# Laying out the weights of an eight-core decoder kernel as one run per partition

## The diff under test

The host lays the weights out anew before the launch. `packed_b` writes each of the 44 units of the second half as a block of 128 x 4096 floats, `packed_a` and `packed_qk` each unit of the first half as a block of 128 x 2048 or 128 x 1024, and the `lr` weights become 128 x 128. The loads then read one block, 16 KB, 8 KB, 4 KB or 512 B in one run per partition. What lies in SBUF afterwards is the same in every byte, and the instructions of the five engines, their order and their waits are the same.

```diff
+def by_rows(w):
+    return w.reshape(-1, P, w.shape[1]).transpose(1, 0, 2)
+
+def packed_a(w_in, w_out):
+    w, o = by_rows(w_in), by_rows(w_out)
+    units = []
+    for h in range(GH):
+        units += [w[:, KHALF * u:KHALF * (u + 1), c + h * DV:c + (h + 1) * DV] for c in (VCOL, ZCOL) for u in range(2)]
+        units += [o[:, 4 * h + 2 * u:4 * h + 2 * u + 2] for u in range(2)]
+    return [u.reshape(P, UE) for u in units]
...
+def packed_b(b_w_in, wk0, w_kv, b_w_out):
+    w_b, w_s, o_b, wk_e = by_rows(b_w_in), by_rows(w_kv), by_rows(b_w_out), by_rows(wk0)
+    units = []
+    for u in range(UNITS):
...
+            unit = w_b[:, :, col:col + 512]
...
+        units.append(unit.reshape(P, 2 * UE))
+    return units
...
-        def half_unit(col, u):
-            return (w_a[:, KHALF * u:KHALF * (u + 1), col:col + DV], KHALF, DV, G_A + KHALF * u)
+        def half_unit(h, kind, u):
+            return (w_first[6 * h + kind + u], KHALF, DV, G_A + KHALF * u)
...
-                sp.dma_start(unit_view(raw[slot], unit), unit[0]).then_inc(raw_full[slot], 16)
+                sp.dma_start(raw[slot][:, 0:unit[1] * unit[2]], unit[0]).then_inc(raw_full[slot], 16)
...
-                    sp.dma_start(raw_lr[:, :, :], w_a[:, :, LRCOL:LRCOL + RANK]).then_inc(lr_in, 16)
+                    sp.dma_start(raw_lr[:, :, :], w_lr).then_inc(lr_in, 16)
...
-                sp.dma_start(slot_view(u), big_unit(u)).then_inc(w_in[PLACE[u]], 16)
+                sp.dma_start(ring[PLACE[u]], w_second[u]).then_inc(w_in[PLACE[u]], 16)
```

More of the change, by code:

```diff
@@ L232, in staged, with packed_qk, trunk @@
     return n % 2, STAGED[n - 2][1:] if n >= 2 else None
-def trunk(nc, x, a_w_in, w_gate_up, a_w_out, wk0, w_kv, b_w_in, b_w_out, gains, final_norm, consts, core_consts, out):
+def by_rows(w):
[7 more added lines that the diff above has]
+    return [u.reshape(P, UE) for u in units]
+A_V, A_Z, A_OUT = 0, 2, 4
+def packed_qk(w_in):
+    w = by_rows(w_in)
+    return [w[:, :, (h + i * GH) * P:(h + i * GH + 1) * P].reshape(P, KC * P) for h in range(GH) for i in range(2)]
+def packed_b(b_w_in, wk0, w_kv, b_w_out):
+    w_b, w_s, o_b, wk_e = by_rows(b_w_in), by_rows(w_kv), by_rows(b_w_out), by_rows(wk0)
+    units = []
+    for u in range(UNITS):
+        s, i = u - u % 4, u % 4
+        pair_col = 512 * (i // 2) + (DI // 2) * (i % 2)
+        if s in (U_Q0, U_Q1, U_Q2, U_Z):
+            col = DI * {U_Q0: 0, U_Q1: 1, U_Q2: 2, U_Z: GROUPS}[s] + pair_col
+            unit = w_b[:, :, col:col + 512]
+        elif s == U_WK:
+            unit = wk_e[:, :, 256 * i:256 * (i + 1)]
+        elif s == U_OUT:
+            h = (0, HH, 4, HH + 4)[i]
+            unit = o_b[:, h:h + 4, :]
+        else:
+            col = DI * {U_K1: 1, U_K2: 2, U_V0: GROUPS, U_V1: GROUPS + 1, U_V2: GROUPS + 2}[s]
+            col += 512 * i if s in (U_K1, U_V1) else pair_col
+            unit = w_s[:, :, col:col + 512]
+        units.append(unit.reshape(P, 2 * UE))
+    return units
+def trunk(nc, x, w_lr, w_gate_up, w_qk, w_first, w_second, gains, final_norm, consts, core_consts, out):
     ctx = ExitStack()
@@ L392, in trunk @@
             sem(n) for n in ("x2_done", "ss_done", "root", "xf_done", "y_done", "out_done"))
[L394 to L398, removed]
-        def half_unit(col, u):
-            return (w_a[:, KHALF * u:KHALF * (u + 1), col:col + DV], KHALF, DV, G_A + KHALF * u)
+        def half_unit(h, kind, u):
+            return (w_first[6 * h + kind + u], KHALF, DV, G_A + KHALF * u)
         def qk_a(h, i):
-            return (w_a[:, :, h * P + i * GH * P:h * P + i * GH * P + P], KC, P, G_A)
+            return (w_qk[2 * h + i], KC, P, G_A)
         def out_unit(h, u):
-            return (o_a[:, 4 * h + 2 * u:4 * h + 2 * u + 2, :], 2, DM, G_OUT + 2 * u)
+            return (w_first[6 * h + A_OUT + u], 2, DM, G_OUT + 2 * u)
         def v_a(h, u):
-            return half_unit(VCOL + h * DV, u)
+            return half_unit(h, A_V, u)
         def head_units(h, last):
-            units = [v_a(h, 0), v_a(h, 1), half_unit(ZCOL + h * DV, 0), half_unit(ZCOL + h * DV, 1)]
+            units = [v_a(h, 0), v_a(h, 1), half_unit(h, A_Z, 0), half_unit(h, A_Z, 1)]
             units += [out_unit(h - 1, 1)] if last else [qk_a(h + 1, 0), qk_a(h + 1, 1)]
@@ L427, in turns @@
                 body(h, Span(after(B_HEAD, HEAD, h), SHORT if h == GH - 2 else HEAD))
[L430 to L443, removed]
         def low_view(u):
@@ L1879 @@
     shared = {n: np.ascontiguousarray(v) for n, v in dict(
-        x=x[0], a_w_in=a_w_in[0], w_gate_up=np.concatenate([a_w_gate_up[0], a_b_gate[0:1]], 0), a_w_out=a_w_out[0],
-        wk0=np.asarray(w_kv)[:, 0:DI].T, w_kv=w_kv, b_w_in=b_w_in[0], b_w_out=b_w_out[0],
+        x=x[0], w_lr=by_rows(np.asarray(a_w_in[0])[:, LRCOL:LRCOL + RANK]),
+        w_gate_up=np.concatenate([a_w_gate_up[0], a_b_gate[0:1]], 0),
+        w_qk=np.stack(packed_qk(np.asarray(a_w_in[0]))),
+        w_first=np.stack(packed_a(np.asarray(a_w_in[0]), np.asarray(a_w_out[0]))),
+        w_second=np.stack(packed_b(np.asarray(b_w_in[0]), np.asarray(w_kv)[:, 0:DI].T, np.asarray(w_kv), np.asarray(b_w_out[0]))),
         gains=np.concatenate([np.asarray(g).reshape(-1, P).T for g in (a_norm[0], kv_norm, b_norm[0], a_g_out[0])], 1),
```

## The program it belongs to

```python
proj = h @ w_in                    # layer 1: 1024 x 5136: q, k, v, z, lr
q, k, v, z, lr = jnp.split(proj, [GLA_DK, 2 * GLA_DK, ...], axis=-1)
...                                # chunked gated linear attention, norm, silu(z)
x = x + o @ w_out                  # 2048 x 1024
kv = (rmsnorm(x, kv_norm) @ w_kv).reshape(B, S, 2, N_GROUPS, DIL_HEADS, DIL_HEAD_DIM)   # 1024 x 12288
...
proj = h @ w_in                    # layer 2: 1024 x 8192: three groups of queries, z
...                                # three windowed softmax attentions, merged by their lse
x = x + (o * silu(z)) @ w_out      # 2048 x 1024
return rmsnorm(x, final_norm)
```

## Baseline

| | |
|---|---|
| three runs, us | 738.38, 744.78, 749.09; median 744.78 |
| profiled execution, slowest core (core 0), span | 746.6 us; its own time is not listed beside its span |
| spans of the eight cores | 720.7 to 746.6 us |
| TensorE / VectorE / ScalarE / GpSimd busy | 688.1 / 357.5 / 261.3 / 45.9 us |
| DMA packets, bytes | 69372, 126.54 MB, mean 170 GB/s |

### One profiled run, no edit

One profiled execution on the slowest core, in us unless ns is written; L12 is line 12 of the kernel. 1 busy time (PEld: TensorE's weight loads), 2 busy tenths in 40 slices (PEclk: granted clock), 3 DMA queues, 4 the chain that ended last, 5 costly groups with the idle time before them and its releaser, 6 DMA issues.

```text
span 746.6 us, 9021 instructions; the slowest of 8 cores (720.7 to 746.6 us)
## 1 busy us (share of the span) xinstructions
PE 688.1 (92%) x3586; PEld 499.6 (67%) x3586; DVE 357.5 (48%) x817; ACT 261.3 (35%) x486; POOL 45.9 (6%) x62
## 2 busy tenths in 40 slices
PE   4899999999999999999999489995959999999785
PEld 3688888888888888888886245552417736569561
DVE  3777277672776737855685221221125348522001
ACT  5555353253532535442424223332134424322000
POOL 0041001310013100320000000000000000000000
PEclk9999999999999999999999889998858878888989
DMA  7331143311333113331399989999998999855592
GB/s 212 114 111 31 28 145 130 112 29 30 119 107 113 30 28 119 108 113 57 79 215 250 273 242 279 232 272 275 277 314 235 283 283 309 288 161 183 153 341 98
DMA packets 69372, 126.54 MB, mean 170 GB/s; under 512 B 2609, under 2 KB 19121, under 8 KB 69330
## 3 DMA queue, kind: packets, MB, share of 16 engines
q1 hardware_dynamic: 69330, 125.97, 56.3%
HBM read 125.70 MB, written 0.26 MB: 169 GB/s over the span
## 4 chain that ended last, share of the span: by engine, by line
PE 77%; DMA 19%; ACT 1%; DVE 1%; issue 1%; SPq 0%; ACTq 0%; DVEq 0%
PE PJ L1359 44%; PE PJ L1588 9%; PE AT L1359 8%; DMA arena<-in_b_w_in 8%; DMA wstore<-in_w_kv 5%; DMA arena_f<-in_b_w_in 4%; PE AT L1472 3%; PE PJ L1596 2%; DMA arena<-in_b_w_out 2%; PE PJ L1649 2%; PE PJ L1807 1%; PE AT L1495 1%; DMA x<-in_x 1%; PE AT L1416 1%; PE PJ L1657 1%
## 5 line engine op out<-in xcount | busy, mean ns | idle before, releaser
L1359 PE MATMUL PJ<-wstore_r,hT_hi 128*128 128x512 f32 x512 | 159.9, 393 | 0.0
L1359 PEld LDWEIGHTS PJ<-wstore_r,hT_hi 128*128 128x128 f32 x512 | 94.6, 188 | 19.0
L567 ACT ACTIVATE wstore_r<-wstore,gain 128x128 fp32r<-128x128 f32 (+2 forms) x144 | 78.0, 618 | 68.6 <-PE PJ L1359 68.6
L1359 PE MATMUL PJ<-wstore_r,hT_lo 128*128 128x512 f32 x256 | 99.9, 390 | 0.0
L1359 PE MATMUL PJ<-wstore_r,arena_r 128*128 128x512 f32 x400 | 97.2, 397 | 0.0
L878 DVE SCALAR_TENSOR_TENSOR wstore_r<-wstore,gain,wstore_r 128x128 fp32r<-128x128 f32 (+2 forms) x144 | 87.8, 669 | 16.4 <-ACT wstore_r L567 16.3
L1588 PE MATMUL PJ<-arena,arena_f 128*64 128x512 f32 x208 | 87.0, 678 | 4.4 <-DMA wstore<-in_w_kv 4.4
L1588 PE MATMUL PJ<-wstore,arena_f 128*64 128x512 f32 x144 | 79.2, 705 | 10.1 <-DMA arena<-in_b_w_in 10.1
L1359 PEld LDWEIGHTS PJ<-wstore_r,arena_r 128*128 128x128 f32 x400 | 75.7, 190 | 17.6 <-DVE x L967 0.2
L1359 PEld LDWEIGHTS PJ<-wstore_r,hT_lo 128*128 128x128 f32 x256 | 48.0, 188 | 10.3
L967 DVE TENSOR_TENSOR x<-PJ,x 128x512 f32<-128x512 f32 x64 | 42.8, 687 | 23.6 <-PE PJ L1359 23.3
(11 more groups left out here) (232 smaller groups left out, 996.3 us busy)
## 6 DMA issues: line engine op xcount, KB each, us to landing
arena<-in_w_kv SPq DMA_DIRECT2D x11, 2048.0 KB, 22.4
wstore<-in_w_kv SPq DMA_DIRECT2D x9, 2048.0 KB, 25.3
wstore<-in_a_w_in SPq DMA_DIRECT2D x16, 1024.0 KB, 6.4
arena<-in_b_w_in SPq DMA_DIRECT2D x8, 2048.0 KB, 28.6
wstore<-in_b_w_in SPq DMA_DIRECT2D x6, 2048.0 KB, 25.2
wstore<-in_a_w_out SPq DMA_DIRECT2D x8, 1024.0 KB, 6.0
arena<-in_b_w_out SPq DMA_DIRECT2D x3, 2048.0 KB, 21.7
wstore<-in_a_w_in SPq DMA_DIRECT2D x8, 512.0 KB, 4.6
```

The lines of the kernel that those rows point to most:

```text
L567: ins = nc.scalar.activation(dst[:, j, :], src[:, j, :], ACT.Copy, scale=gain[:, unit[3] + j:unit[3] + j + 1])
L1359: ins = nc.tensor.matmul(out_ap, stat_[a], mov[b], start=start and i == 0, stop=stop and i == 2)
```

## On the chip

Change in run time: -7.1%.

The changed kernel takes **691.42 us** (689.67 to 722.71, four runs) against 744.05 before (738.38 to 749.09, four runs); the ratio is **0.929**, 95% interval 0.922 to 0.937. The forecast was 698 us, with a range of 678 to 730.

A forecast was written before the change was run, and what follows sets the result against it. The second half was held bound by queued weight loads, 7.9 us each against TensorE's 7.0. On core 0, 746.6 - 39.2 (waits) - 11.4 (half clock) + 2 (remaining waits) = 698.0 us, range 678 to 730.

The forecast's parts named there:

- The waits: TensorE's waits for DMAs after 390 us on core 0, 39.2 us, were taken off the time.
- The replay: The 44 second-half loads replayed by the program's rules: core 0 ends at 738.8 with 8.0 us a load, 708.1 with 6.0.
- Which half: The second half's 44 loads give the gain; the first half's start was counted between 0 and 1 us, taken as 0.
- The clock after a wait: After each TensorE wait the clock is 0.50 for some microseconds; six stretches on core 0 cost 11.4 us, taken off.
- The 0.81: Core 0's clock at about 0.8 from 521 to 684 us, explained by no wait; the 698 us forecast kept it.
- the rival without it: No core has the stretch at 0.81, so core 5's number holds for all: 680 us, chance 0.16.
- The rival in which they spread from 404 us to the end: The 0.81 clock holds from 404 us to the end, costing about 30 us: 727 us, chance 0.15.
- The last waits: Waits remaining at the kernel's end, chiefly before the products at L1800: 2 us added to the sum.
- The hand calculation: Last wait, before L1800: load issued at 696.71 is wanted 8.7 us after issue, and 8.0 is just enough.
- The price of a piece: Second-half packets cost 30 ns fixed plus 36.6 ns per KB; larger pieces save the fixed part; 6.0 us a load taken.
- The slow rival: Packed 16 KB runs at power-of-two steps make the sixteen engines collide in memory: about 775 us, chance 0.07.
- The signs: Packets to 14000 or less, DMA share below 0.85, `w_kv` loads below 14 us, late waits under 5 us, no 0.50 from 440 to 700.

The follow-up runs named there:

- third group: Changed kernel with each partition's 16 KB cut into pieces with 256 B gaps: 4 of 4 KB took 711.28 us, 16 of 1 KB took 726.4 us.
- first group: Against the kernel before: only the second half packed, 700.27 us; changed kernel with 2 KB pieces and 256 B gaps, 705.95 us.
- second chip: The changed kernel repeated unchanged on another chip: 696.54 us, ratio 0.943 to the kernel before.
- padded: The kernel before, nothing packed, with 1024 unused columns added to the rows of `b_w_in` and `w_kv`: 713.1 us, ratio 0.952.
- second trace: Profile of the changed kernel's unchanged repeat on another chip: 696.54 us, ratio 0.943 to the kernel before.

## Afterwards

### Why the prediction was right, and where it was wrong

The time, 691.42 us, lies in the stated range and 7 us under the forecast. That it is so near is in part luck. Core 0, for which the sum was made, took 684.8 us and not 698. The sum kept some 19 us of lowered clock that were gone, and put the waits 3 us and the clock after them 3 us too low. The slowest core was another, with longer waits.

**The waits: right.** The kernel was bound by a queue of 7.7 to 7.9 us a unit, and TensorE's 39.2 us of waits for it fell to 4.8 on core 0 and left 10.6 on core 3, the slowest. The time follows the pace through the layouts of each chip. The replay had the size of it too low: from 6.5 to 7.1 us a unit it gave 3.7 us, while the kernel took 15.1 us more from 6.52 to 7.21 (third group) and 5.7 us more from 6.36 to 6.68 (first group). The replay left out the clock after a wait, and it kept TensorE's durations from a trace with a lowered clock, which made its appetite too small (see the signs below).

**Which half: right.** The first half packed alone gives 1.001, and the second alone is 0.7 us above both.

**The clock after a wait: right, but not all of it.** With the waits most stretches at 0.50 went too. The part of core 0's 61.8 us (746.6 to 684.8) that is not waits (39.2 to 4.8) is 27.4 us, and TensorE's busy time fell by 26.9 (688.1 to 661.2). The prediction put 11.4 on the stretches at 0.50. Two stretches after the last waits remain on core 0, with 6.9 us of work, half of it lost, so they gave 8 back.

**The 0.81: the outcome was a rival's.** The rest of those 27.4 us, some 19, fits the stretch from 521 to 684 us, which no core had in the profile after. The forecast of 698 assumed it; the rival without it said 680, from core 5, and core 5 took 682.3. The slowest core came out at 689.2. On the second chip core 0 had four stretches of some 15 us at 0.81 or 0.82 between 512 and 607 us, and the changed kernel took 696.54. So the same layout runs with and without them. The rival in which they spread from 404 us to the end came on neither chip. What sets them stays open; no run here varied it alone.

**The last waits: the term was too small.** I left 2 us for what remained, and on core 3 10.6 remained, 8.7 of them at the end. Those 8.6 us more are nearly the 9 us between 680 and 689.2, though 680 was worked out on another core, and a stretch at 0.50 counts too. The hand calculation took the load issued at 696.71 as alone in the queue and gave it 8.0 us from issue to landing. Now it takes 10.51 us to its use, and the four output units after it land in line behind one another, the last after 17.85 us from its issue. I had looked only at waits that existed before. Issuing these five loads earlier returned 7.1 us.

**The price of a piece: wrong, by four times, and with it the reason for the gain.** The prediction said that the fixed 30 ns of a packet is what larger pieces save. Of the 1.4 us a unit that were saved (7.73 to 6.32), the place of the pieces gave 1.0 (7.73 to 6.73, padded) and their size 0.4. The line of 30 ns a packet came from three windows that differed in matrix and step as well as in piece size. With the place held the same, 8, 32, 64 and 128 packets on each engine give 6.33, 6.52, 6.68 and 7.21 us a unit: (6.68 - 6.33) / 56 = 6 ns and (7.21 - 6.33) / 120 = 7 ns a packet. And a packet of 16 KB took 788 ns and not the line's 630. The 6.0 us that I took instead of the line's 5.0 was near the 6.32 measured, because it leaned on a window's rate and not on the line: the right size for the wrong reason. The Trainium skill's figure for the stack, in "HBM Reference", section "Specifications (TRN2)", of about 358 GB/s a core with both streaming, would be 5.9 us. The 334 GB/s that core 3 carried over 132.6 us is 7% below it.

**The slow rival: the slowness exists, on the other side of the change.** I feared that regular steps make the engines collide in the packed layout. The old `b_w_in` was slow by its steps and the packed layout isn't. That it is a collision in memory is an inference; the runs show the rate alone. The two windows of the earlier trace rows, 216 GB/s for `b_w_in` and 310 for `w_kv`, had shown it, and I read it as a hint against the change when it was the main argument for it. The Trainium skill, "DMA: Bandwidth & Descriptors", section "Latency and other measured facts", says of copies between tensors in HBM that row pitches at large powers of two lose up to half the rate and that 4 KB of padding restores it. The runs agree in kind for loads: 1 MiB from partition to partition took 9.25 us a unit, with 4 KB more 6.51. I cited the page as siding with the change and gave it no term in the sum.

**The signs: four missed.** Packets and SyncE's issues came out as said. The DMA share between 400 and 640 us did not fall below 0.85: it is 0.98 on core 0 up to 521 us and 0.87 from there. I had held TensorE's appetite at 7.0 us a unit; without 0.50 and 0.81 it is (559.07 - 420.97 - 1.1) / 22 = 6.2 us on core 3, by the first products of the sixth and of the 28th unit:

```profile
420.97 0.59 PE L1613 MATMUL PJ<-arena_f 128*64 128x512 f32 x1
...
559.07 0.64 PE L1613 MATMUL PJ<-wstore,arena_f 128*64 128x512 f32 x1
```

At 6.2 against 6.3 the two are nearly level, so the threshold that the prediction gave for the rate moved when the waits went. `arena<-in_w_second` needs 17.9 us to land and not below 14, for the queue is still several deep. TensorE waits 8.7 us for DMAs on core 3 and not less than 5. And a stretch at 0.50 is left there, from 675.7 us, right after the last of those waits.

### What to carry to other kernels

When a kernel streams weights, first look at the step between the pieces that one DMA reads, matrix by matrix, and only then at the size of the pieces: a pad of 4 KB in the rows gave 1.0 of the 1.4 us a unit that a full repacking did, and large pieces at a bad step were worse than small ones (1.100). How far apart the engines of a DMA finish is a sign to look for, but not the price itself. Test size and place apart before fitting a price per packet, since windows of one trace mix them. And after the waits are gone, work out the consumer's pace anew and go through the last loads one by one, for they can't be hidden by depth.

### What the runs showed of the hardware

- A unit of 2 MB in pieces of 2 KB took 8.7 us in a full queue with rows of 32 KB (a partition's pieces 4 MiB apart), 6.9 with rows of 36 KB, and 6.5 with rows of 48 KB (6 MiB apart). Which of the two steps matters, that between rows or that between a partition's pieces, these runs don't separate.
- Sixteen DMA engines reading one unit finished 11.0 us apart on average in the kernel before, and 2.1 us apart in the padded one. The spread doesn't give the pace: `w_kv` before had 9 us of it and 6.5 us a unit.
- With 16 KB pieces a step of 1 MiB between partitions showed in the packet (1129 ns, spread 3.2 us), while 2 KB pieces in the old matrices showed in the spread (packet 110 ns, spread 11.0 us). The two look different in a trace; which engines were slow can't be read from it.
- Beyond 4 KB a larger piece gave 0.2 us a unit, and with all eight cores reading the most that a core carried over 75 us was 345 GB/s (core 6 of the changed kernel's second trace, 419.5 to 494.5 us).
- The same kernel differed by 5 us between two chips (691.42 and 696.54) with the granted clock at 1.00 on one and 0.92 on the other from 521 to 640 us of core 0.
